# Two-layer mLSTM and mixture-of-experts trunk on one core: another order of the opening's loads and products, and four orders in the quads

### Which function is being tuned?

```python
def reference(x, meta_tokens, ...):                  # h: 272 tokens x 1024
    h = concatenate([meta_tokens, x])
    for l in range(2):
        h = h + hybrid_mixer(rmsnorm(h, norm_mix[l]), w_in[l], ..., w_out[l])
        h = h + hier_moe(rmsnorm(h, norm_ffn[l]), ...)
    return rmsnorm(h, norm_final)[:, 16:]

def hybrid_mixer(h, ...):                            # one projection for q, k, v, gates and conv streams
    q, k, v, ig, fg, g_m, cx, cb, cc, g_c = split(h @ w_in)
    y_m = sigmoid(g_m) * head_norm(mlstm(q, k, v, ig, fg))
    y_c = sigmoid(g_c) * (cb * conv3(cc * cx))
    return (y_m + y_c) @ w_out

def hier_moe(t, ...):                                # top-1 group of 4, top-2 of its 4 experts
    hid = silu(t @ w_gate[e]) * (t @ w_up[e])        # 16 experts of width 256
    return sum_e gate[e] * (hid @ w_down[e])
```

### What does the change do?

Opening: half of tile 0 is loaded between the parts of h, the other half before the last part, tile 1 in halves. TensorE takes the gate step and the products of blocks 4 to 7 one block at a time. GpSimd squares blocks 0 to 3 itself, ScalarE the others. In the quads: the loads of one quad of the last layer take all gate and up tiles ahead of the down tiles; ScalarE makes two splits instead of three early in the last quad of the last layer; ScalarE splits tile 2 of layer 1 after the activations of h; VectorE gates the second pair of each layer's first quad before the down splits.

```diff
@@ -154,7 +154,12 @@
 
 def sums_before(i):
 
-    return sum(n - 1 for n in SUMMED_AT[:i])
+    return sum(n - 1 for n in SUMMED_AT[:i]) + (SUMMED_AT[0] if i else 0)
+
+
+def sq_count(i, k):
+
+    return i * KT + k + 1 - SUMMED_AT[0]
 
 
 BY_ACT = 2
@@ -240,7 +245,7 @@
     return l == 0 and n == 0
 
 
-HI_FIRST, AGAIN_HI = [1, 0, 2, 3], [1, 2]
+HI_FIRST, AGAIN_HI = [1, 0, 2, 3], [1]
 
 
 FOLDED = KT // 2
@@ -445,7 +450,7 @@
         padded = sem("padded")
         raw_landed = [sem(f"raw_landed{i}") for i in range(RING)]
         early_landed = [sem(f"early_landed{i}") for i in range(1, EARLY + 1)]
-        half_landed = [sem(f"half_landed{i}") for i in range(2)]
+        half_landed = [sem(f"half_landed{i}") for i in range(3)] + [raw_landed[raw_slot(1)]]
         half_hi = sem("half_hi")
         half_lo = sem("half_lo")
         again_landed = sem("again_landed")
@@ -642,6 +647,11 @@
                 ks = slice(i * KT // H_PARTS, (i + 1) * KT // H_PARTS)
                 sp.dma_start(h_t[:, ks, :], h_in[:, ks, :]).then_inc(h_loaded[i], 16)
 
+            def load_half(n, i):
+
+                half = slice(i * D // 2, (i + 1) * D // 2)
+                sp.dma_start(raw_at(0, n)[:, half], dense_w[0, n][:, half]).then_inc(half_landed[n * 2 + i], 16)
+
             def load_params(l):
                 sp.dma_start(prm_all[:, l, :], params[:, l, :]).then_inc(prm_loaded[l], 16)
 
@@ -711,12 +721,14 @@
             for l in range(DEPTH):
                 if l == 0:
                     load_params(0)
-                    for i in range(H_PARTS):
-                        load_h(i)
-                    for i in range(2):
-                        half = slice(i * D // 2, (i + 1) * D // 2)
-                        sp.dma_start(raw_at(0, 0)[:, half], dense_w[0, 0][:, half]).then_inc(half_landed[i], 16)
-                    load_dense(0, 1)
+                    load_h(0)
+                    load_h(1)
+                    load_half(0, 0)
+                    load_h(2)
+                    load_half(0, 1)
+                    load_h(3)
+                    load_half(1, 0)
+                    load_half(1, 1)
                     load_params(1)
                     for n in range(2, RING):
                         load_dense(0, n)
@@ -734,9 +746,10 @@
                 load_dense(l, DENSE - 1)
                 load_down(l, 0, 1)
                 for q in range(1, QUADS):
-                    load_gu(l, q, 0, range(GU_TILES // 2))
+                    ahead = GU_TILES // 2 if l + 1 < DEPTH or q > 1 else GU_TILES
+                    load_gu(l, q, 0, range(ahead))
                     load_down(l, q, 0)
-                    load_gu(l, q, 0, range(GU_TILES // 2, GU_TILES))
+                    load_gu(l, q, 0, range(ahead, GU_TILES))
                     load_gu(l, q, 1)
                     load_down(l, q, 1)
                 if l + 1 < DEPTH:
@@ -800,9 +813,16 @@
                             .then_inc(decay_masked, 1)
             def add_squares(i):
 
+                if i == 0:
+                    for k in range(SUMMED_AT[0]):
+                        pool.wait_ge(h_loaded[k * H_PARTS // KT], 16)
+                        pool.tensor_tensor(norm_buf[:, k, :], h_t[:, k, :], h_t[:, k, :], ALU.mult).then_inc(sq_added, 1)
                 for k in range(1, SUMMED_AT[i]):
-                    pool.wait_ge(sq_ready, i * KT + k + 1)
-                    if k > 1:
+                    if i == 0:
+                        pool.wait_ge(sq_added, SUMMED_AT[0] + k - 1)
+                    else:
+                        pool.wait_ge(sq_ready, sq_count(i, k))
+                    if i and k > 1:
                         pool.wait_ge(sq_added, sums_before(i) + k - 1)
                     pool.tensor_tensor(norm_buf[:, 0, normed(i)], norm_buf[:, 0, normed(i)], norm_buf[:, k, normed(i)],
                                        ALU.add).then_inc(sq_added, 1)
@@ -1029,22 +1049,21 @@
             act.wait_ge(padded, 1)
             act.preload_act_table_set("natural_log_exp_and_others")
             act.wait_ge(prm_loaded[0], 16)
-            def first_half(i):
+            def half_hi_of(n, i):
 
                 half = slice(i * D // 2, (i + 1) * D // 2)
-                act.wait_ge(half_landed[i], 16)
-                act.activation(w_at(0, 0)[0][:, half], raw_at(0, 0)[:, half], ACT.Copy, scale=W_SCALE)\
+                act.wait_ge(half_landed[n * 2 + i], 16)
+                act.activation(w_at(0, n)[0][:, half], raw_at(0, n)[:, half], ACT.Copy, scale=W_SCALE)\
                    .then_inc(hi_done if i else half_hi, 1)
 
             for k in range(KT):
                 act.wait_ge(h_loaded[k * H_PARTS // KT], 16)
                 raw_hi(0, k)
-                if k == 1:
-                    square(0, 0)
-            first_half(0)
-            first_half(1)
-            hi_dense(0, 1)
-            for k in range(1, KT):
+                if k in (3, 5):
+                    half_hi_of(0, (k - 3) // 2)
+            half_hi_of(1, 0)
+            half_hi_of(1, 1)
+            for k in range(SUMMED_AT[0], KT):
                 square(0, k)
             hi_dense(0, 2)
             hi_dense(0, 3)
@@ -1116,7 +1135,7 @@
                     if q + 1 == QUADS:
                         act.wait_ge(rounds_ready, OPEN + l + 1)
                         first, last = rounds_at_value(act, l), rounds_at_value(act, l + 1)
-                    first_downs = 3
+                    first_downs = 3 if ahead else FT
                     for p in range(2):
                         pr = qd * 2 + p
                         if p == 0:
@@ -1161,8 +1180,6 @@
                             hi_dense(l + 1, 0)
                     if q + 1 < QUADS:
                         take_gathered(l, qd + 1, 1)
-                    elif ahead:
-                        hi_dense(l + 1, 2)
 
                 act.preload_act_table_set("natural_log_exp_and_others")
                 with act.If(last > first):
@@ -1173,6 +1190,7 @@
                         raw_hi(l + 1, k)
                     square(l + 1, k)
                 if l + 1 < DEPTH:
+                    hi_dense(l + 1, 2)
                     hi_dense(l + 1, 3)
             act.wait_ge(fin_loaded, 16)
             for k in range(KT - BY_ACT, KT):
@@ -1379,7 +1397,7 @@
             def spill_rounds(l, first, last):
 
                 if l + 1 < DEPTH:
-                    dve.wait_ge(hi_done, (l + 1) * DENSE + EARLY)
+                    dve.wait_ge(hi_done, (l + 1) * DENSE + HI_FIRST.index(2))
                 with dve.Fori(first, last) as rd:
                     with dve.Fori(0, QUADS) as q:
                         it = rd * QUADS + q
@@ -1436,17 +1454,22 @@
                     dve.wait_ge(again_hi, len(AGAIN_HI) * (l + 1))
 
             split_gates(0)
+            def half_lo_of(n, i):
+
+                half = slice(i * D // 2, (i + 1) * D // 2)
+                hi, lo = w_at(0, n)
+                dve.wait_ge(hi_done if i else half_hi, n + 1)
+                dve.scalar_tensor_tensor(lo[:, half], raw_at(0, n)[:, half], W_SCALE, hi[:, half], ALU.mult, ALU.subtract)\
+                   .then_inc(lo_done if i else half_lo, 1)
+
             for k in range(KT):
                 raw_low(0, k)
-            for i in range(2):
-                half = slice(i * D // 2, (i + 1) * D // 2)
-                hi, lo = w_at(0, 0)
-                dve.wait_ge(hi_done if i else half_hi, 1)
-                dve.scalar_tensor_tensor(lo[:, half], raw_at(0, 0)[:, half], W_SCALE, hi[:, half], ALU.mult, ALU.subtract)\
-                   .then_inc(lo_done if i else half_lo, 1)
-            lo_dense(0, 1)
+                if k in (3, 5):
+                    half_lo_of(0, (k - 3) // 2)
+            half_lo_of(1, 0)
+            half_lo_of(1, 1)
             for k in range(FOLDED + 1, KT):
-                dve.wait_ge(sq_ready, k + 1)
+                dve.wait_ge(sq_ready, sq_count(0, k))
                 if k > FOLDED + 1:
                     dve.wait_ge(sq_folded, k - FOLDED - 1)
                 dve.tensor_tensor(norm_buf[:, FOLDED, :], norm_buf[:, FOLDED, :], norm_buf[:, k, :], ALU.add)\
@@ -1784,11 +1807,12 @@
                         fill_slots(l, q + 1)
                         if q == 1 and l + 1 < DEPTH:
                             split_gates(l + 1)
-                        for i in range(FT):
+                        for i in range(FT if q else 0):
                             split_down(qd, 1, i)
                         gated(qd, 1)
                         hidden_rest(qd, 0)
-                        split_down(qd, 1, FT)
+                        for i in range(FT if q else 0, FT + 1):
+                            split_down(qd, 1, i)
                         hidden_rest(qd, 1)
                         split_down(qd, 1, DOWN - 1)
                         fill_gates(l, q + 1)
@@ -1834,7 +1858,7 @@
             def mean_square(k):
 
                 cols = normed(DEPTH)
-                pe.wait_ge(sq_ready, DEPTH * KT + k + 1)
```

(15 more changed lines are left out.)

### What does the profiler show before the change?

The page is one execution under the profiler, slowest core; times in us unless marked ns, Lnnn a source line. Parts: engine busy times, 40 slices in busy tenths (PEclk is TensorE's granted clock), DMA queues, the critical chain, the costliest instruction groups (busy, mean ns, idle before and its releaser), DMA issues.

```text
span 653.2 us, 13076 instructions
## 1 busy us (share of the span) xinstructions
PE 639.8 (98%) x5194; PEld 469.9 (72%) x5194; DVE 486.4 (74%) x900; ACT 359.8 (55%) x632; POOL 90.7 (14%) x123
## 2 busy tenths in 40 slices
PE   8999999999999999999999999999999999999995
PEld 7788888888887645546368888888888873544633
DVE  7978577487584697796698785876858658878667
ACT  7765453543472665566395645444554448656734
POOL 4240120110202000000022403113011200000001
PEclk9999999999999999999999999999999999999998
DMA  8659849567361199999963498594964508999971
GB/s 323 219 160 331 320 125 401 208 231 261 123 190 37 55 394 407 410 408 409 367 228 103 156 367 310 170 412 162 324 224 158 168 0 317 410 410 408 409 302 66
DMA packets 48401, 171.15 MB, mean 262 GB/s; under 512 B 5456, under 2 KB 6736, under 8 KB 48336
## 3 DMA queue, kind: packets, MB, share of 16 engines
q1 hardware_dynamic: 48336, 170.26, 70.4%
HBM read 169.19 MB, written 1.05 MB: 261 GB/s over the span
## 4 chain that ended last, share of the span: by engine, by line
PE 85%; DVE 7%; DMA 3%; SPq 2%; ACT 1%; issue 1%; DVEq 0%; ACTq 0%
PE acc L1847 17%; PE acc L1849 17%; PE acc L1848 17%; PE acc L2122 11%; PE num L1940 3%; PE acc L2099 2%; DMA raw<-moe_w 2%; PE num L2099 2%; SPq L680 1%; DVE w_lo L1281 1%; PE b_s L2027 1%; PE b_t L2027 1%; PE num L1847 1%; PE num L1848 1%; PE num L1849 1%; PE b_s L2240 1%
## 5 line engine op out<-in xcount | busy, mean ns | idle before, releaser
L1847 PE MATMUL acc<-x_parts,w_hi 128*128 128x272 f16 (+2 forms) x856 | 236.7, 277 | 0.4 <-ACT sig_m L931 0.3
L1848 PE MATMUL acc<-x_parts,w_hi 128*128 128x272 f16 (+2 forms) x856 | 236.6, 276 | 0.0
L1849 PE MATMUL acc<-x_parts,w_lo 128*128 128x272 f16 (+2 forms) x856 | 236.6, 276 | 0.0
L1213 DVE SCALAR_TENSOR_TENSOR w_lo<-raw,w_hi 128x1024 f16<-128x1024 f32 x124 | 151.5, 1226 | 28.1 <-ACT w_hi L864 27.8
L864 ACT ACTIVATE w_hi<-raw 128x1024 f16<-128x1024 f32 x124 | 126.5, 1050 | 38.1 <-DMA raw<-dense_w 37.9
L2122 PE MATMUL acc<-m_raw,x_parts 128*64 128x512 f32 x440 | 97.4, 595 | 0.0
L1847 PEld LDWEIGHTS acc<-x_parts,w_hi 128*128 128x128 f16 x856 | 83.7, 98 | 15.4 <-issue 1.3
L1849 PEld LDWEIGHTS acc<-x_parts,w_lo 128*128 128x128 f16 x856 | 83.7, 98 | 13.2
L1848 PEld LDWEIGHTS acc<-x_parts,w_hi 128*128 128x128 f16 x856 | 83.8, 98 | 13.0
L2122 PEld LDWEIGHTS acc<-m_raw,x_parts 128*64 128x64 f32 x440 | 30.6, 137 | 58.6 <-issue 58.4
L807 POOL TENSOR_TENSOR norm_buf<-norm_buf 128x272 f32<-128x272 f32 (+1 forms) x12 | 10.0, 831 | 249.3 <-ACT norm_buf L884 248.0
(11 more groups left out here) (343 smaller groups left out, 1038.0 us busy)
## 6 DMA issues: line engine op xcount, KB each, us to landing
m_raw<-moe_w SPq DMA_DIRECT2D x154, 512.0 KB, 11.7
raw<-dense_w SPq DMA_DIRECT2D x124, 512.0 KB, 5.2
raw<-moe_w SPq DMA_DIRECT2D x38, 512.0 KB, 12.3
m_raw<-dense_w SPq DMA_DIRECT2D x3, 512.0 KB, 13.3
h_t<-h_in SPq DMA_DIRECT2D x4, 272.0 KB, 4.3
out_t<-norm_buf SPq DMA_DIRECT2D x3, 256.0 KB, 2.7
raw<-dense_w SPq DMA_DIRECT2D x2, 256.0 KB, 5.4
prm_all<-params SPq DMA_DIRECT2D x2, 146.5 KB, 4.2
```

Of the source, the lines that this page charges most:

```text
L1213: dve.scalar_tensor_tensor(lo, raw_at(l, n), W_SCALE, hi, ALU.mult, ALU.subtract).then_inc(lo_done, 1)
L1847: pe.matmul(dst, hi, rhi, start=first, stop=False)
L1848: pe.matmul(dst, hi, rlo, start=False, stop=False)
L1849: return pe.matmul(dst, lo, rhi, start=False, stop=last)
```

### What were the times without the change?

| | |
|---|---|
| measured, 3 runs | 655.76 us median, 654.44 to 656.16 |
| profiled execution | 654.92 us, span 653.2 us |
| TensorE, VectorE, ScalarE, GpSimd busy | 98%, 74%, 55%, 14% of the span |
| a dense matmul of 128x272, f16 (L1847) | one starts each 0.116 us, 0.277 us each with its pipeline |
| split of a 128x1024 tile | ScalarE 1050 ns (L864), VectorE 1226 ns (L1213), 1217 ns (L1281) |
| an add of squares on GpSimd | 831 ns mean of 12 (L807) |
| memory traffic | 171.15 MB, mean 262 GB/s over the span |

### What happened to the run time?

Run time stayed within half a per cent, down by 0.35%.

| | before | after |
|---|---|---|
| time, median of 9 each | 655.76 us | 653.25 us |
| range | 654.31 to 656.95 | 652.54 to 655.11 |
| ratio, 95% interval | | 0.9965 (0.9951 to 0.998) |
| profiled execution, span | 654.92, 653.2 us | 655.11, 653.4 us |

What follows compares the result with a forecast made beforehand. With TensorE busy for 98% of the span, its waits were taken to count. Gains of 1.4 (opening), 0.9 (layer 0's first quad), 0.2 (moved tile) and 0.2 (sigmoid) sum to 2.7 us: 655.76 to 653.1, range 651.2 to 655.3.

Steps and rivals of the forecast that it cites:

- The opening gains 1.4 us: Opening: the third tile's first product was to start at 15.3 us instead of 16.73, a gain of 1.4 us.
- The step that failed: Opening: tile 1, in halves, was to end near 14.0 us, with GpSimd's squares and sums in time with it.
- h is complete near 8.5 us instead of 7.0: Opening: 0.5 MB of weights ahead of h's last part, at some 0.4 MB per us, delay h to near 8.5 us.
- The case it named for a slower kernel: Opening: h's last part lands past 11 us and later down splits delay first quads: about 657.5 us; slower given 0.05.
- Tile 0 ends near 10.9 us: Opening: all but two blocks of tile 0 multiplied before h completes, so it ends near 10.9 us instead of 12.8.
- The first quad of layer 0 gives 1.3 us, less 0.4 for dense loads: Layer 0's first quad: new order removes about 1.3 us of TensorE's wait for VectorE's residue; 0.4 off for dense loads.
- The tile moved off ScalarE gives 0.2: End of layer 0: moving the tile off ScalarE may give 0.2 us, where TensorE's wait is 0.5.
- The wait removed in layer 1 comes back: Layer 1's first quad: its removed wait returns as a wait for the last weights; counted as nothing.
- Nothing for the reordered loads: Layer 1's load stream, running at 409 and 389 GB/s: the reordered loads were counted as no gain.
- The earlier sigmoid: Last quad: the earlier sigmoid may give 0.2 us.

### Why the total was right and the opening wrong

The cause of the measured gain is the order of work in the expert quads: put alone into the kernel before, the four orders gave 652.08 us against 654.73 beside it (ratio 0.9957, interval 0.994 to 0.9974), and in the traces 2.95 us. The new opening takes some of it back in the traces, because GpSimd squares blocks of h while VectorE splits them. The forecast of 653.1 us met the measured 653.25 by luck: in the traces the opening came out 3.3 us worse than forecast and the quads 1.65 us better (2.95 for 1.3), and these errors partly cancel. (The traces put the total at -1.1 us and the times at -2.3; the traced execution was the slowest of its nine.)

- **"The opening gains 1.4 us": wrong, it loses 1.86 in the trace.** The step that failed asked of GpSimd's squares only whether they are done in time. They are (all squares and sums by 11.5 us). What they do to VectorE was not asked. While GpSimd runs, one split of 128x272 takes up to 1009 ns instead of 499, and a half split up to 1243 instead of 688. The four VectorE operations on the path took 4.09 us; the same four took 2.37 without GpSimd beside them, so this is 1.7 us. With nothing but the squares moved to GpSimd in the old kernel, tile 0 started at 12.01 us instead of 10.06 and the kernel took 657.64 us, ratio 1.004. With nothing but the squares taken from GpSimd in the new one, the mean started at 15.87 instead of 17.66. The warning was in the profile of before: VectorE's three sums of squares took up to 818 ns beside GpSimd's sums; after, with GpSimd finished, they took 429 to 443. The Trainium skill, page "GPSIMD Engine Reference", section "Key points", says that GpSimd shares its SBUF interfaces with VectorE and contends with instructions that have two SBUF inputs. The slowed splits and sums have two, and the traces agree.
- **"h is complete near 8.5 us instead of 7.0": its start was misread.** What landed at 6.99 us in the kernel before was the third of h's four parts; the last landed at 7.76. After the change it landed at 9.46 us, and at 8.96 and 8.81 in the two kernels with the same load order and ScalarE's squares. The case it named for a slower kernel, a landing past 11 us, did not come.
- **"Tile 0 ends near 10.9 us": wrong also without the squares.** It ended at 14.7 us, and at 12.9 without GpSimd's squares, where the old opening had 12.8. In the old opening all eight gate steps ran while TensorE waited for the weights, and 48 tile products followed from 10.06 us: 48 x 0.116 = 5.6 us. In the new one four gate steps, 12 products, stand behind the first half's split, at 8.07 us in the earliest case seen: 60 x 0.116 = 7.0 us. That ends at 15.0 instead of 15.6, so by this estimate 0.6 us was the most to be had. Measured with ScalarE's squares: a mean at 15.87, and at 15.40 with four warm-up products fewer, while four executions of the old opening lay between 15.40 and 15.81.
- **"The first quad of layer 0 gives 1.3 us, less 0.4 for dense loads": the mechanism was right, the deduction was not needed.** The stage fell by 1.45 us with that order alone, and nothing of it came back in layer 0.
- **"The tile moved off ScalarE gives 0.2": it gives 0.4.** The stage from layer 0's experts to layer 1's took 312.71 us with all four orders and 313.13 or 313.16 in the kernels that kept the tile where it was; none of the other orders acts there. But the 0.5 us that TensorE waited at that place, and from which the 0.2 was taken, is still 0.5 in the kernel after; the gain came in the tiles behind it, and which wait gave it is not shown.
- **"The wait removed in layer 1 comes back": true of that order alone.** It gained 0.52 us and lost 0.37 in the last quad, where TensorE waited 0.8 us instead of 0.4.
- **"Nothing for the reordered loads": wrong.** The stream of layer 1 was not bound by bandwidth alone. It had a hole after its start (slices at 55 and 120 GB/s near 544 us), ahead of the stretch from 556 to 605 us whose average is 409 GB/s. Filling it moved the last loads forward and took 0.95 us off the last quad. The earlier sigmoid, counted at 0.2, added nothing once the loads came in time.

Counted again by stages: 1.86 - 1.45 - 0.41 - 0.52 + 0.37 - 0.95 = -1.10 us in the traces, against -2.3 timed (1.3 to 3.2). The opening's 1.86 holds 0.75 in which ScalarE waited for a late load; how often that happens, no run here tells. That the opening costs something in the timed executions is clear only for the squares in the old opening (657.64 against 654.73 us).

### What carries over to other kernels?

Before work is given to an idle GpSimd, look whether VectorE's operations at that time read two operands from SBUF and stand on the path; find a place in the profile where both already run together and compare VectorE's durations there. Count for each such operation the rest of the GpSimd operation that it meets. When work is moved ahead of a wait, count what then stands behind it: TensorE's filler work in a wait is free only where it was. And before a stream of loads is called bound by bandwidth, look at its first microseconds in fine slices, and at what a load stands behind in the line of issues.

### What did the runs show of the hardware that was not expected?

- Beside GpSimd's elementwise work VectorE's operations took up to twice as long: 818 ns instead of 429 for a sum of 128x272 f32, 1009 instead of 499 for a split of the same size. The traces read as turns, not as a slower rate. Each of the four splits of h that began during a GpSimd operation in the changed kernel ended 0.30 us after it (0.297 to 0.302), and both half splits 0.55 us after it. Where VectorE had begun first, GpSimd's operation was the longer one: in the kernel before, VectorE's split of a whole tile began at 11.46 us and kept its length, and GpSimd's sum, begun at 11.83, took 1476 ns instead of 777. In order: GpSimd's sums and that split in the kernel before, then VectorE's sums before and after (x count: shortest/middle/longest ns):

```profile
L807 POOL TENSOR_TENSOR norm_buf<-norm_buf x3: 777/777/1476, 11.8 to 14.4; 128x272 f32<-128x272 f32 x3
L1213 DVE SCALAR_TENSOR_TENSOR w_lo<-raw,w_hi x1: 1226/1226/1226, 11.5 to 11.5; 128x1024 f16<-128x1024 f32 x1
L1452 DVE TENSOR_TENSOR norm_buf<-norm_buf x3: 549/818/818, 13.1 to 14.6; 128x272 f32<-128x272 f32 x3
L1475 DVE TENSOR_TENSOR norm_buf<-norm_buf x3: 429/442/443, 14.0 to 15.0; 128x272 f32<-128x272 f32 x3
```

- The 24 rows of the warm-up products took 4.37, 4.44, 4.50, 5.07, 5.33, 5.49 and 5.49 us in the seven traces where their code is the same. They started 0.21 us apart, and in the shorter cases 0.11 us apart for the last ones, while the granted clock's column stood at 1.00 for all of it.
- The lower clock level (1.2 GHz) was granted in one trace before 12 us, where TensorE was busy for 1.12 us from 8 to 10 us and for 1.19 from 10 to 12, and in four other traces near 215 us after stretches in which TensorE was fully busy. Each time it cost 1.3 to 1.5 us. In the trace of the changed kernel TensorE was busy for 1.48 and 0.95 us in the same two stretches and the clock stayed at 1.00. Why it fell in the one case and not in the other, and why near 215 us, the runs do not tell.
